# Where ScalarE evicts an expert's result, and where pieces 2 and 3 are split, in a top-2-of-8 expert loop

**Trace summary.** How to read it: one execution, slowest core, us unless ns; L and a number is a source line. 1 busy time by engine, 2 the same in 40 slices (tenths; PEclk the granted TensorE clock), 3 DMA queues, 4 the chain that set the end, 5 groups by cost and what they waited for, 6 DMA issues and landing times.

```text
span 1594.0 us, 21334 instructions
## 1 busy us (share of the span) xinstructions
PE 1521.1 (95%) x8019; PEld 1308.2 (82%) x8019; DVE 1267.0 (79%) x1022; ACT 1016.6 (64%) x880; POOL 66.8 (4%) x88
## 2 busy tenths in 40 slices
PE   6897999999899998999999999999999999999993
PEld 6896989999897887888888888888888888888883
DVE  5987656555669657888888888888888888888886
ACT  5344554334464646777777777777777777777774
POOL 3200013000020001000000000000000000000000
PEclk9998999999999998999999999999999999999997
DMA  9643549955443436999999999999999999999993
GB/s 348 229 159 107 171 150 324 358 175 182 159 158 106 136 116 220 383 370 376 391 371 369 395 377 365 396 372 374 391 371 376 392 368 376 393 382 361 393 386 122
DMA packets 211360, 476.06 MB, mean 299 GB/s; under 512 B 8081, under 2 KB 32834, under 8 KB 211312
## 3 DMA queue, kind: packets, MB, share of 16 engines
q1 hardware_dynamic: 203568, 448.82, 77.8%
q0 software_dynamic: 6304, 21.26, 4.1%
q10 hardware_dynamic: 1440, 5.31, 0.8%
HBM read 454.92 MB, written 20.45 MB: 298 GB/s over the span
## 4 chain that ended last, share of the span: by engine, by line
issue 61%; PE 31%; DVE 5%; ACT 1%; DMA 1%; POOL 0%; POOLq 0%; SPq 0%; DVEq 0%; ACTq 0%
PE bank L1493 6%; PE bank L1495 6%; PE bank L1494 6%; DVE z L1055 1%; PE bank L1506 1%; PE bank L1508 1%; DVE w_lo L366 1%; PE bank L1507 1%; PE bank L1729 1%; PE bank L1730 1%; PE bank L1731 1%; PE bank L1593 1%; PE bank L1665 1%; PE bank L1616 1%; PE bank L1681 1%
## 5 line engine op out<-in xcount | busy, mean ns | idle before, releaser
L366 DVE TENSOR_TENSOR w_lo<-raw,w_hi 128x2048 fp32r<-128x2048 f32 (+1 forms) x422 | 960.5, 2288 | 226.5 <-ACT w_hi L361 226.4
L361 ACT ACTIVATE w_hi<-raw 128x2048 fp32r<-128x2048 f32 (+1 forms) x422 | 806.6, 1913 | 253.9 <-PE bank L1818 104.5
L1816 PE MATMUL bank<-w_hi,xe_hi 128*128 128x512 f32 x896 | 354.8, 396 | 1.2 <-DVE w_lo L366 0.4
L1818 PE MATMUL bank<-w_hi,xe_lo 128*128 128x512 f32 x896 | 349.7, 390 | 0.0
L1817 PE MATMUL bank<-w_lo,xe_hi 128*128 128x512 f32 x896 | 349.4, 390 | 0.0
L1493 PE MATMUL bank<-act_hi,w_hi 128*128 128x256 f32 x816 | 234.6, 287 | 7.1 <-issue 4.2
L1494 PE MATMUL bank<-act_lo,w_hi 128*128 128x256 f32 x816 | 232.3, 285 | 0.0
L1495 PE MATMUL bank<-act_hi,w_lo 128*128 128x256 f32 x816 | 232.3, 285 | 0.0
L1816 PEld LDWEIGHTS bank<-w_hi,xe_hi 128*128 128x128 f32 x896 | 168.6, 188 | 37.4 <-DVE w_lo L366 4.1
L1818 PEld LDWEIGHTS bank<-w_hi,xe_lo 128*128 128x128 f32 x896 | 168.4, 188 | 36.0
L1817 PEld LDWEIGHTS bank<-w_lo,xe_hi 128*128 128x128 f32 x896 | 168.7, 188 | 33.6
(11 more groups left out here) (262 smaller groups left out, 1257.5 us busy)
## 6 DMA issues: line engine op xcount, KB each, us to landing
raw<-in_w_gu_moe_dram SPq DMA_DIRECT2D x227, 1024.0 KB, 7.4
raw<-in_w_down_moe_dram SPq DMA_DIRECT2D x112, 1024.0 KB, 7.4
raw<-in_w_gu_dense_dram SPq DMA_DIRECT2D x22, 1024.0 KB, 6.0
raw<-in_w_in_dram SPq DMA_DIRECT2D x16, 1024.0 KB, 8.4
raw<-in_w_down_dense_dram SPq DMA_DIRECT2D x11, 1024.0 KB, 5.4
x_sorted<-stat POOLq DMA_DIRECT2D x17, 512.0 KB, 12.2
raw<-in_w_mem_kv_dram SPq DMA_DIRECT2D x8, 1024.0 KB, 6.6
raw<-in_w_out_dram SPq DMA_DIRECT2D x8, 1024.0 KB, 4.9
```

Source lines behind the costliest of these rows:

```text
L361: nc.scalar.activation(w_hi[q % SPLIT][:, 0:n], raw[q % RAW][:, 0:n], ACT.Copy).then_inc(hi_done, 1)
L366: nc.vector.tensor_tensor(w_lo[q % SPLIT][:, 0:n], raw[q % RAW][:, 0:n], w_hi[q % SPLIT][:, 0:n].bitcast(F32), ALU.subtract).then_inc(lo_d ...
L1816: mm(dst, xe_hi[:, kk, :], hi[:, k, :], start=kk == 0, stop=False)
L1818: ins = mm(dst, xe_lo[:, kk, :], hi[:, k, :], start=False, stop=kk == KD - 1)
```

**Timings so far.**

| what | before |
|---|---|
| median of three runs | 1596.21 us |
| profiled execution | 1595.81 us, span 1594.0 us |
| TensorE matmul busy | 1521.1 us (95%) |
| VectorE, ScalarE busy | 1267.0 us (79%), 1016.6 us (64%) |
| granted TensorE clock | 0.983 of full speed |
| one low split (L366), one high split (L361) of 128x2048, by group | 2288 ns, 1913 ns |
| first and last eviction of `y_rows` (16 in eight turns) | 738.1 us, 1571.7 us |

**Reference program.**

```python
def swiglu(h, w_gu, w_down):
    g, u = jnp.split(h @ w_gu, 2, axis=-1)
    return (jax.nn.silu(g) * u) @ w_down

def moe_swiglu(h, w_router, w_gu, w_down):        # 256 tokens, D 1024
    logits = (t @ w_router).astype(jnp.float32)
    top_vals, top_idx = lax.top_k(logits, 2)
    top_w = jax.nn.softmax(top_vals, axis=-1)
    ...
    for e in range(8):                            # w_gu[e] 1024 x 7168, w_down[e] 3584 x 1024
        out = out + gates[:, e:e + 1] * swiglu(t, w_gu[e], w_down[e])
    return out.reshape(b, s, d)
```

**Patch.** In ScalarE's stream the high split of the next turn's piece 2 moves from in front of the wait for the expert's last matmul, the eviction and the store to the head of the next turn. In VectorE's stream the low splits of pieces 1 and 2 move across the turn's boundary into the next turn. Ahead of the first turn ScalarE splits only pieces 0 and 1, and VectorE only piece 0. The rings, the loads and TensorE's order stay as they are.

```diff
--- before.py
+++ after.py
@@ -47,6 +47,7 @@
 SPLIT = 3
 AHEAD = SPLIT - 1
 AHEAD_E = SPLIT
+READY_HI, READY_LO = 2, 1
 X_AT = 16
 
 
@@ -830,7 +831,7 @@
                 nc.scalar.activation(xn[:, t, :], xn[:, t, :], ACT.Copy, scale=rstd[:, t:t + 1]).then_inc(tok_scaled, 1)
             act.wait_ge(tok_scaled, NT)
             nc.scalar.activation(tok_hi[:, :, :], xn[:, :, :], ACT.Copy).then_inc(tok_split, 1)
-            hi_upto(MOE0 + AHEAD_E - 1)
+            hi_upto(MOE0 + READY_HI - 1)
             preload(ACT.Exp)
             act.wait_ge(margins, 1)
             for t in range(NT):
@@ -870,7 +871,7 @@
                             act.wait_ge(used, before + MOE0)
                         nc.scalar.activation(a_hi[c % 2][:, :], bank[6 + c % 2][:, :], ACT.Copy).then_inc(m_ahi, 1)
 
-                    hi(AHEAD_E, 4)
+                    hi(READY_HI, 4)
                     silu(0)
                     for c in range(1, CE):
                         b = 6 * c - 2
@@ -881,7 +882,7 @@
                     a_split(CE - 1)
                     hi(6 * CE - 1, 6 * CE)
                     gather_hi(it + 1)
-                    hi(NE_PIECE, NE_PIECE + AHEAD_E)
+                    hi(NE_PIECE, NE_PIECE + READY_HI)
                     act.wait_ge(used, before + (MOE0 + NE_PIECE))
                     act.wait_ge(y_stored, it * 16 + 16)
                     for b in range(2):
@@ -1363,7 +1364,7 @@
             link(nc.vector.tensor_reduce(cnt[:, 0:1], bank[6][:, NT * E:(NT + 1) * E], AX.X, ALU.max))
             link(nc.vector.tensor_scalar(cnt[:, 1:2], cnt[:, 0:1], float(SLOTS), 1.0, ALU.is_gt, ALU.add))
             nc.vector.tensor_copy(passes[:, :], cnt[:, 1:2]).then_inc(routed, 1)
-            lo_upto(MOE0 + AHEAD_E - 2)
+            lo_upto(MOE0 + READY_LO - 1)
             in_order = bank[6][:, 0:NT * E].rearrange("p (j t e) -> p j t e", j=1, t=NT).broadcast_to([P, 2, NT, E])
             link(nc.vector.tensor_tensor(hot_rank[:, :, :, :], in_order, hot[:, :, :, :], ALU.mult))
             link(nc.vector.tensor_reduce(rank[:, :, :], hot_rank[:, :, :, :], AX.X, ALU.add))
@@ -1388,7 +1389,6 @@
                                             xe_hi[:, 4 * b:4 * b + 4, :].bitcast(F32), ALU.subtract).then_inc(xe_lo_done, 1)
 
             gather_lo(0)
-            lo_upto(MOE0 + AHEAD_E - 1)
 
             dve.wait_ge(routed, 1)
             n_pass = dve.value_load(passes[0:1, 0:1], min_val=1, max_val=2)
@@ -1413,7 +1413,7 @@
                         nc.vector.tensor_tensor(a_lo[c % 2][:, :], bank[6 + c % 2][:, :], a_hi[c % 2][:, :].bitcast(F32),
                                                 ALU.subtract).then_inc(m_alo, 1)
 
-                    lo(AHEAD_E, 6)
+                    lo(READY_LO, 6)
                     product(0)
                     lo(6, 8)
                     a_split(0)
@@ -1432,7 +1432,7 @@
                     a_split(CE - 1)
                     lo(6 * CE - 1, 6 * CE)
                     gather_lo(it + 1)
-                    lo(NE_PIECE, NE_PIECE + AHEAD_E)
+                    lo(NE_PIECE, NE_PIECE + READY_LO)
             for t in range(NT):
                 dve.wait_ge(y_back[t][0], 16)
                 link(nc.vector.scalar_tensor_tensor(out=res[:, t, :], in0=back[:, 0, t, :], scalar=gw[:, 0, t, :],
```

**Predicted.** The prediction took TensorE to bound the expert loop, losing time only where a piece is split late. Its terms, 6.2 + 1.0 - 1.8 = +5.4 us, gave 1601.6 us, range 1598.5 to 1604.5.

**After the run.** Change in run time: +0.46%.

The changed kernel takes 1604.03 us (median of five runs, 1602.15 to 1604.94), the kernel before 1596.21 us (median of five runs, 1593.77 to 1597.38). The ratio is 1.0046, 95% interval 1.0036 to 1.0057: slower by 7.8 us, with 5.7 to 9.1 us inside the interval. The span of the profiled execution is 1601.5 us against 1594.0 us.

A forecast was written before the change was run, and what follows sets the result against it.

The forecast's parts named there:

- What bounds the loop: Expert loop: TensorE is the bound, busy 2.72 us per piece of weights, losing time only where a piece is not yet split.
- Boundaries: Turn between experts: the old 0.34 us wait becomes 1.23 us at piece 2; 0.89 us lost at each of seven, 6.2 us.
- First turn: Loop entry: piece 1's low split moves out of the routing stage and ends after TensorE wants it, about 1.0 us lost.
- Tail: Last turn: no split stands ahead of the eviction, so the last store leaves 1.83 us sooner, all on the path to the end.
- the 1.12 us: ScalarE behind the eviction: 1.12 us called "issue", the store's issue and the loop's turn, before the next high split.
- The way to "not slower": Gap behind ScalarE's eviction mostly vanishes, piece 2 is split in time, near 1592 us; chances: faster 0.07, within 0.2% 0.13.

The follow-up runs named there:

- VectorE's part alone: Against the kernel before, only VectorE's low splits of pieces 1 and 2 moved into their own turn, ScalarE unchanged: 1598.65 us, ratio 1.0017.

**Why the direction was right and the size too small.**

The changed kernel took 7.8 us longer, and 6.5 to 7.0 us of that are the change's. They come from ScalarE's wait for its own eviction and its issue of the store, which with the loop's turn behind them leave it idle for 1.11 us and came to stand in front of the high split of piece 2 of the next expert. TensorE needs that piece split 5.4 us after it has begun the next expert. In the changed kernel the piece takes the eviction (1.09 us), the idle 1.11 us, the high split (1.92) and the low split (2.29), and TensorE begins piece 2 1.34 us late at each of seven boundaries, where it was 0.34 us late before. Proof: with the changed order kept and the store and the wait moved to GpSimd, the kernel took 1595.93 us instead of 1604.03 us, and the loop lost 8.85 us; with the wait alone put back on ScalarE it took 1600.72 us.

- **What bounds the loop.** The forecast said that TensorE is the bound and that a piece split late is lost time. It held: each change in ScalarE's idle time came back in the loop's length, 0.75 us a boundary for the wait and 0.52 us for the store's issue.
- **Boundaries, forecast 0.89 us each, 6.2 us in all; measured 1.00 and 7.02 us.** The mechanism was right and the term 0.11 us too small. The forecast let the eviction run from 0.20 us behind the start of the next expert's first matmul, as the split before it did, and for 1.06 us; it started at 0.28 us and took 1.09 us, which is the 0.11 us.
- **First turn, forecast +1.0 us; measured +1.20 us.** VectorE's low split of piece 1, moved out of the routing stage, started at the loop's entry after 0.95 us in which VectorE was idle, and TensorE began the piece 1.04 us late (622.28 against 621.24 us), as forecast. The forecast didn't count that its first matmul after the wait takes 0.50 us instead of 0.39. With VectorE's part alone the kernel took 1598.65 us, and with that split put back the entry's loss was gone.
- **Tail, forecast -1.8 us; measured -1.75 us** from TensorE's last matmul to the end. The store's issue stood 3.48 us behind that matmul before and 1.76 us in the changed kernel. Whether all of it reaches the end is less certain than the hit suggests: with the eviction first as well, the time to the end was 1.78 us shorter in one other kernel, but only 0.54 us shorter in the one where the split of piece 2 follows the eviction, though its store's issue stood at 1.77 us. Why is not shown.
- **The missing 1 us lies ahead of the loop.** The terms give +6.5 us in the profiled executions; another 1.03 us had already passed when the routing was reached, in a part where the change only takes one high split off ScalarE. The time to that point was between 607.3 and 609.9 us in seven kernels with otherwise the same instructions there. In the changed kernel's execution TensorE was 0.19 us behind at 75 us and 0.90 us behind at 88 us; the granted clock between 70 and 80 us, where TensorE took up work again after 4.25 us of idle time, was 0.67 of full speed and not 0.83 as before. The medians show the same: 28 further runs of the kernel before took 1595.17 us on average where their mean granted clock was 0.983 (13 runs) and 1597.56 us where it was 0.980 or 0.981 (15 runs). The changed kernel had four runs at 0.981, on average 1604.13 us, and one at 0.983, 1602.15 us. At like clock it is 6.6 and 7.0 us slower, close to the 6.5 us of the terms; the rest of the 7.8 us fits a different mixture of the two clocks, which the forecast could not know.
- **The name of the 1.12 us was wrong.** The forecast took the idle time behind the eviction for "the store's issue and the loop's turn". It left out the wait for the eviction: with store and wait elsewhere ScalarE went from the eviction through the turn into the next split without a gap, and with the wait put back the gap was 0.59 us. What the turn costs behind a wait, where nothing hides it, is not shown. The sum didn't suffer, since the whole gap moved, but the expectation of a later run did: with the eviction first and the split of piece 2 ahead of the store the kernel took 1593.98 us, not 1597.6 us, because a split in progress hides wait and issue.
- **The way to "not slower".** The forecast's rival was that the gap vanishes once ScalarE is no longer late. In the changed kernel it stayed at 1.11 us, so the rival did not come about. The time it named, about 1592 us, was the right order for a kernel whose gap is really gone: 1593.98 us was measured.
- The Trainium skill, "DMA: Bandwidth & Descriptors", section "Issuing engines are not separate DMA queues", says that starting DMAs on several engines saves only the sequencer's time to initiate them, "which is usually small relative to the DMA itself". The trace agrees: the issue is 0.52 us of ScalarE's time, and the store lands 2.7 to 8.4 us after it. Yet here it was on the path of TensorE's next piece, seven times.

**What to carry to other kernels.**

Before moving a short operation ahead of a long one, count what follows it on its engine: a wait for its own result and a store's issue are free behind a long instruction that still runs and cost their full length behind a short one. Here the eviction could go first at no loss if the next split went in front of the wait and the store (1593.98 us); with wait and store in front of the split it cost 1.00 us a boundary. The label "issue" on a gap doesn't say which of wait, issue and loop's turn fills it; taking them out one at a time does, as long as one remembers that what is left may be hidden behind the instruction in front, as the turn was here.

**What the runs showed of the hardware.**

- The turn of a loop cost no time that the timeline shows where an instruction was still running, neither on ScalarE (eviction at 856.40 for 1.09 us, next split at 857.37, with the turn between) nor on VectorE (4.53 us for two splits around it). Behind a wait its cost is not separated. Entering the loop, which reads the number of passes, left VectorE idle for 0.95 us and ScalarE for 0.91 us.
- ScalarE's wait for its own last eviction, with the turn behind it, left it idle for 0.59 us, and moved the next instruction by 0.70 us (from 0.97 to 1.67 us behind the eviction's start). The Trainium skill, "Perfetto Trace Analysis", section "Optimizing Scalar/DVE Operations", says that the write-acknowledgement half of an operation's profiled latency overlaps with the next instruction. The trace agrees in kind: without a wait the next instruction starts 0.12 us before the eviction's recorded end, with the wait 0.58 us behind it.
- A store's wait and issue ran beside a 1.92 us activation on the same engine: the issue started at 856.75, inside the split of 856.46, and the next split followed at 858.27 without a gap.
- After 4.25 us of idle time TensorE's granted clock between 70 and 80 us was 0.83 of full speed in the execution before and 0.67 in the one after, on the same instructions; meanwhile TensorE fell behind by 0.7 us. Executions of one kernel fell into two groups by mean granted clock, 1595.17 us at 0.983 and 1597.56 us at 0.980 to 0.981.
